# Gated linear attention: three coarse levels written into one PSUM slot, so that five slots instead of seven are masked and summed

## The chip, the core and the metric

The kernel runs on one core of a Trainium2 chip. Its time is the device time of one execution, in microseconds, from the start of the program to its end. A time is given as the median of several executions; here 1 us is 0.022% of the whole.

## What is computed

The program is a stack of two mixer layers and then a second block, which holds three recurrent branches and an MLP. The change touches only `gated_linear_attention`, which the first two branches of the second block call: branch a with 8 heads (key and value width 128), branch b with 4 heads (key width 128, value width 256), over 1024 positions in chunks of 64.

```python
def step(state, inp):                      # one chunk of 64 positions, per head
    b = jnp.cumsum(gi, axis=-2)            # log decay per key channel
    o_inter = einsum('bhck,bhkv->bhcv', qi * jnp.exp(b), state)
    ...                                    # a[i, j] = sum_k q_ik k_jk exp(b_ik - b_jk) for j <= i
    o = o_inter + jnp.einsum('bhij,bhjv->bhiv', a, vi)
    state = jnp.exp(b_last)[..., None] * state + einsum('bhck,bhcv->bhkv', ki * jnp.exp(b_last - b), vi)
```

The matrix `a` is 64 x 64 and lower triangular. The decay inside the exponent differs for each key channel, so `a` is no plain product of q and k. A pair (i, j) is charged to a level instead: at level l (0 to 5) the chunk is cut into blocks of 2 * 2^l positions, and the pairs whose j lies in the first half of a block and whose i lies in its second half belong to level l. For those pairs the decay can be split at the middle of the block, and a product of two scaled operands gives it. The diagonal is a seventh term, the plain product of q and k.

## The kernel before, in words

`gated_linear` works on pairs of chunks: one step m (0 to 95; 12 heads times 8) is 128 positions of one head, two chunks of 64. For each step and level there is an operand `X[:, ..., lev, :]` (128 channels x 128 positions), in which the first half of each block holds scaled k and the second half scaled q. These are the parts of a step, with the engine that does them:

- TensorE, `exponents` (L2391): sums of log decays as products, into `g_px`; ScalarE, `exps` (L2187): their exponentials, into `g_X`. They run 12 steps ahead. GpSimd (L2361) and VectorE, `state_factors` (L2287, L2289, L2291), multiply k and q in, for four steps at a time.
- TensorE, `level_products(m)` (L2409): for each of the six levels and both chunks X.T @ X, a 64 x 64 product, and the seventh product of k and q. The seven results of a chunk stand side by side in one PSUM bank, `g_pa`, as 7 x 64 = 448 columns; chunk 0 lies in partitions 0 to 63, chunk 1 in 64 to 127.
- VectorE, `mask(m)`: one multiplication of the 448 columns with 0/1 masks into `g_products` (L2295), then one reduction over the seven into `g_am`, 64 columns (L2299).
- TensorE, `turn_k(m + 1)` (L2420), ScalarE, `take_k` (L2195): k turned, and taken out of PSUM. TensorE, `state_products(m)` (L2432), VectorE, `states(m)` (L2313, L2315): the new state.
- TensorE, `outputs(m)` (L2446 with the state, L2450 with `g_am` and v); ScalarE (L2243, L2244) takes the result out and sums its squares.
- Once per head there is preparation of a later head: TensorE `turn_decay` (L2380), ScalarE L2159, L2162, L2165 (each change of function loads a table), L2179 and L2171, VectorE L2258, L2264 and `decay_rest` (L2269, `g_ltL`).

The order of each engine's work is written out by hand, and semaphores are waited for in that order. On TensorE a round is

```python
for m in range(M):
    if m + 1 < M:
        level_products(m + 1)
    if m + 2 < M:
        turn_k(m + 2)
    for p in exps_at(m):
        exponents(p)
    ...                              # turn_decay of a later head at one m of eight
    if m + 1 < M:
        state_products(m + 1)
    outputs(m)
```

`outputs(m)` waits for the mask and state of its own m, which VectorE did a round earlier, for ScalarE's copy of the output before it, and for `take_k(m + 2)`. `level_products(m + 1)` waits for `mask(m)`'s multiplication, which frees the bank. A TensorE instruction uses the whole array (128*128 in the profile's rows) or a part of it, by the rows and columns that it needs: 128*64 for the 64-column products, 64*64 for L2450. For fp32 operands each product is two passes, each with a weight load of its own.

Of the kernel before, what the change touches and what calls it, by code (L numbers as in the profile page):

```python
# [20 lines left out]
P = 128  # L21
# [1977 lines left out]
def gated_linear(C):  # L1999
# [3 lines left out]
    LV = 6  # L2003
    NB = LV + 2
    TC = 64
    NP = SEQ // P
    M = H * NP
    HP = NP // 2
    NH = H * 2
    RING = 4  # L2010
    SR = 6
    first = lambda n: n < A_HEADS
    width = lambda n: VA if first(n) else VB
    at = lambda m: (m // NP, m % NP)
    half_of = lambda m: m // HP
    in_loads = [16 * (n // 3 + 1) + 16 * sum(1 for j in range(n % 3, n + 1, 3) if not first(j)) for n in range(H)]
    with ExitStack() as st:
        sb = lambda n, s, dt=F32: st.enter_context(nc.sbuf_tensor(f"g_{n}", s, dt))
        sem = lambda n: nc.alloc_semaphore(f"g_{n}")
        z = sb("z", [P, 2, SEQ])  # L2020
        q = sb("q", [P, 3, SEQ])
        k = sb("k", [P, 3, SEQ])
        v = sb("v", [P, 2, NP, VB])
        lt = sb("lt", [P, 2, SEQ])
        ltT = sb("ltT", [P, 2, NP, P], F32R)
        ltL = sb("ltL", [P, 2, NP, P], F32R)
        X = sb("X", [P, RING, NB, HP * P])
        el = sb("el", [P, RING, NP])
        masks = sb("masks", [P, LV + 1, TC])
        sums = sb("sums", [P, NB * TC])  # L2030
        sums_r = sb("sums_r", [P, NB * TC], F32R)
        products = sb("products", [P, LV + 1, TC])
        am = sb("am", [P, 2, TC])
        kd = sb("kd", [P, 2, P])
        S = sb("S", [P, SR, VB])
# [6 lines left out]
        pa = st.enter_context(nc.psum_tensor("g_pa", [P, CH], F32))  # L2042
        pko = st.enter_context(nc.psum_tensor("g_pko", [P, CH], F32))
        pv = st.enter_context(nc.psum_tensor("g_pv", [P, 2, CH], F32))
        levels = pa[:, 0:(LV + 1) * TC].rearrange("p (l t) -> p l t", t=TC)
        pkd = pko[:, 0:P]
        pS = lambda c, dv: pv[:, c, 0:dv]
        po = lambda dv: pko[:, P:P + dv]
# [318 lines left out]
        def _(pe):  # L2367
# [26 lines left out]
            def level_products(m):  # L2394
                n, p = at(m)
                hf, j = half_of(m), m % HP
                if j == 0:
                    pe.wait_ge(s_X, hf + 1)
                if m >= 1:
                    pe.wait_ge(s_pm, m)  # L2400
                for lev in range(LV + 1):
                    for c in range(2):
                        if lev < LV:
                            t = slice(j * P + c * TC, j * P + (c + 1) * TC)
                            a = b = X[:, hf % RING, lev, t]
                        else:
                            t = slice(p * P + c * TC, p * P + (c + 1) * TC)
                            a, b = k[:, n % 3, t], q[:, n % 3, t]
                        mm = pe.matmul(levels[c * TC:(c + 1) * TC, lev, :], a, b, start=True, stop=True)  # L2409
                mm.then_inc(s_A, 1)  # L2410

            def turn_k(m):
# [45 lines left out]
            for p in range(4, 8):  # L2458
                exponents(p)
            pe.wait_ge(s_zero, 1)  # L2460
            level_products(0)
            turn_k(0)
            turn_k(1)
            state_products(0)
# [7 lines that stand above are left out]
                for a, i in head_prep(m):  # L2472
                    if i == 5:
                        turn_decay(a)
# [3 lines that stand above are left out]
# [1456 lines left out]
def tables():  # L3934

    import numpy as np
    f = np.float32
    out = {"t_ident": np.eye(P, dtype=f)}
    for name, n in (("t_dft_x", SEQ), ("t_dft_c", CTX)):
        jk = np.outer(np.arange(n), np.arange(n)) % n  # L3940
        ang = 2 * np.pi * jk / n
        out[name] = (np.stack([np.cos(ang), np.sin(ang)]) / np.sqrt(n)).astype(f)
    ang = 2 * np.pi * (np.outer(np.arange(QK), np.arange(QK)) % QK) / QK
    chan = np.zeros((2, P, P))
    for o in (0, QK):
        chan[0, o:o + QK, o:o + QK] = np.cos(ang) / np.sqrt(QK)
        chan[1, o:o + QK, o:o + QK] = -np.sin(ang) / np.sqrt(QK)
    out["t_chan"] = chan.astype(f)
    out["t_nyq"] = ((1.0 - 2.0 * (np.arange(P) % 2)) / np.sqrt(SEQ)).astype(f)[:, None]
    out["t_flip"] = np.ascontiguousarray(np.eye(P, dtype=f)[::-1])  # L3950
    band = np.zeros((P, 5, 4, P))
    L = 4 * P
    for g, w in enumerate(WINDOWS):
        full = np.zeros((L, L))
        for t in range(L):
            a, b = max(t - w // 2, 0), min(t + w - w // 2 - 1, L - 1)
            full[a:b + 1, t] = 1.0 / (b - a + 1)
        full -= np.eye(L)
        for kind, (r, c) in enumerate(((0, 0), (1, 1), (3, 3), (0, 1), (1, 0))):
            band[:, kind, g, :] = full[r * P:(r + 1) * P, c * P:(c + 1) * P]  # L3960
    out["t_band"] = band.astype(f)
    t = np.arange(SEQ)
    half = QK // 2
    inv = (10000.0 ** (-np.arange(0, half, 2, dtype=f) / half)).astype(f)
    r, c = (t // 64).astype(f)[:, None] * inv, (t % 64).astype(f)[:, None] * inv
    ang = np.concatenate([r, r, c, c], axis=1).astype(np.float64)
    sign = np.tile(np.repeat([-1.0, 1.0], QK // 4), 2)
    out["t_rope"] = np.stack([np.cos(ang), np.sin(ang) * sign]).astype(f)

    i = np.arange(CK)  # L3970
    out["t_causal"] = (i[:, None] <= i[None, :]).astype(f)
    tc = 64
    i = np.arange(tc)
    decay = np.zeros((tc, 8, tc))
    lv64 = np.zeros((tc, 7, tc))
    for q in range(6):
        sz = 1 << q
        for t in range(tc):
            mid = t // (2 * sz) * 2 * sz + sz - 1
            decay[:, q, t] = ((i > t) & (i <= mid)) | ((i > mid) & (i <= t))  # L3980
        lv64[:, q, :] = ((i[:, None] // (2 * sz)) == (i[None, :] // (2 * sz))) & ((i[:, None] // sz) % 2 == 0) & ((i[None, :] // sz) % 2 == 1)
    decay[:, 6, :] = i[:, None] <= i[None, :]
    decay[:, 7, :] = i[:, None] > i[None, :]
    lv64[:, 6, :] = np.eye(tc)
    out["t_decay"] = np.concatenate([decay, decay]).reshape(P, 8 * tc).astype(f)
    out["t_levels64"] = np.concatenate([lv64, lv64]).astype(f)
    lv64_t = lv64.transpose(2, 1, 0)
    out["t_levels64_t"] = np.concatenate([lv64_t, lv64_t]).astype(f)
    return out
# [77 lines left out]
```

## Time and profile before

| | |
|---|---|
| three executions, us | 4560.57, 4563.6, 4564.49 |
| median, us | 4563.6 |
| span of the profiled execution, us | 4562.1 |
| gated linear attention, first to last level product, us from the start | 2885.9 to 3247.0 |

The profiled execution's own time is not given apart from its span; the median of the three lies 1.5 us over that span. The stage that the change touches takes about 365 us, 8% of the span. In the rows below PE is TensorE's matmul, PEld its weight loads, DVE VectorE, ACT ScalarE, POOL GpSimd.

### The profile page before, as it was taken

What the parts mean: (1) busy time and instruction counts of PE and PEld (TensorE: products, weight loads), DVE (VectorE), ACT (ScalarE), POOL (GpSimd) and SP (SyncE); (2) the same over time, 40 slices, a digit from 0 to 9 for tenths busy, and PEclk for the clock granted to TensorE, in tenths of its full rate; (3) what the DMA queues carried; (4) which work ended last, traced back from release to release, by engine and by line L of the source; (5) the groups of instructions that cost most, each with busy time, mean ns of one, the idle gap of its engine ahead of it and who ended that gap; (6) DMA issues with size and microseconds to landing.
All of it is one profiled execution on the core that took longest, in us unless ns stands there. A gap on an engine that the chain in (4) does not pass through costs nothing. (4 is left out here: it accounts for less than half of the span.)

```text
span 4562.1 us, 66543 instructions
## 1 busy us (share of the span) xinstructions
PE 4115.5 (90%) x26381; PEld 3202.9 (70%) x26381; DVE 2743.6 (60%) x3549; ACT 1845.1 (40%) x3376; POOL 747.8 (16%) x831
## 2 busy tenths in 40 slices
PE   7999889889988979999999999688689968999997
PEld 1888667668856767888888786465378854788786
DVE  1413777651277756555655654687577756666789
ACT  0312465531145643222222332787566623433533
POOL 0200400020040011000101200576212112222001
PEclk9999999999999989999999999799799989999998
DMA  7434411134331122332323232222301038224232
GB/s 268 163 110 156 145 61 49 55 128 151 111 136 58 49 107 79 102 120 85 128 93 117 95 120 79 66 67 76 112 31 53 25 128 315 88 102 157 103 128 79
DMA packets 257763, 489.79 MB, mean 107 GB/s; under 512 B 33992, under 2 KB 70056, under 8 KB 257212
## 3 DMA queue, kind: packets, MB, share of 16 engines
q1 hardware_dynamic: 257472, 485.80, 30.5%
q8 instruction: 196, 3.21, 0.3%
q14 instruction: 95, 0.78, 0.1%
HBM read 345.74 MB, written 140.00 MB: 106 GB/s over the span
## 5 line engine op out<-in xcount | busy, mean ns | idle before, releaser
L1028 DVE TENSOR_TENSOR p_tl<-spare,p_th 128x1024 fp32r<-128x1024 f32 x156 | 199.4, 1279 | 362.6 <-ACT p_th L900 362.6
L900 ACT CAST p_th<-spare 128x1024 fp32r<-128x1024 f32 x156 | 163.6, 1049 | 570.4 <-PE p_ps L852 570.4
L316 PE MATMUL p_ps<-p_wh,hi 128*128 128x512 f32 x896 | 352.7, 394 | 5.8 <-DVE p_wl L484 5.8
L316 PE MATMUL p_ps<-p_wl,hi 128*128 128x512 f32 x896 | 350.6, 391 | 0.0
L316 PE MATMUL p_ps<-p_wh,lo 128*128 128x512 f32 x896 | 350.5, 391 | 0.0
L852 PE MATMUL p_ps<-p_th,p_xh 128*128 128x512 f32 x784 | 310.6, 396 | 2.0 <-DVE p_tl L1028 2.0
L852 PE MATMUL p_ps<-p_th,p_xl 128*128 128x512 f32 x784 | 310.3, 396 | 0.0
L852 PE MATMUL p_ps<-p_tl,p_xh 128*128 128x512 f32 x784 | 310.3, 396 | 0.0
L852 PE MATMUL p_ps<-p_xh,p_th 128*128 128x512 f32 x672 | 266.2, 396 | 1.0 <-DVE p_tl L1028 1.0
L852 PE MATMUL p_ps<-p_xl,p_th 128*128 128x512 f32 x672 | 265.3, 395 | 0.0
L852 PE MATMUL p_ps<-p_xh,p_tl 128*128 128x512 f32 x672 | 264.1, 393 | 0.0
L484 DVE TENSOR_TENSOR p_wl<-p_raw,p_wh 128x2048 fp32r<-128x2048 f32 x40 | 91.5, 2292 | 243.0 <-ACT p_wh L408 243.0
L979 POOL TENSOR_TENSOR p_stg<-p_stg,onorm 128x512 f32<-128x512 f32 x48 | 75.8, 1610 | 789.8 <-ACT p_stg L911 789.8
L316 PEld LDWEIGHTS p_ps<-p_wh,hi 128*128 128x128 f32 x896 | 169.4, 189 | 41.4 <-DVE p_wl L484 6.5
L316 PEld LDWEIGHTS p_ps<-p_wh,lo 128*128 128x128 f32 x896 | 169.3, 189 | 35.8
L316 PEld LDWEIGHTS p_ps<-p_wl,hi 128*128 128x128 f32 x896 | 169.5, 189 | 34.7
L408 ACT CAST p_wh<-p_raw 128x2048 fp32r<-128x2048 f32 x40 | 76.2, 1910 | 255.7 <-PE p_ps L316 248.3
L1782 ACT COPY a_pT<-a_ps 128x512 f32<-128x512 f32 (+1 forms) x200 | 96.1, 510 | 195.6 <-PE a_ps L1717 193.8
L852 PEld LDWEIGHTS p_ps<-p_th,p_xh 128*128 128x128 f32 x784 | 147.6, 188 | 38.3 <-DVE p_tl L1028 3.1
L1729 PEld LDWEIGHTS a_ps<-v,a_pT 128*128 128x128 f32 x1312 | 163.3, 199 | 14.6 <-ACT a_pT L1782 10.1
L852 PEld LDWEIGHTS p_ps<-p_th,p_xl 128*128 128x128 f32 x784 | 147.6, 188 | 35.4
L1729 PE MATMUL a_ps<-v,a_pT 128*128 128x128 f32 x1312 | 166.6, 284 | 6.5 <-ACT a_pT L1782 6.5
(485 smaller groups left out, 10551.4 us busy)
## 6 DMA issues: line engine op xcount, KB each, us to landing
spare<-w_in SPq DMA_DIRECT2D x56, 1024.0 KB, 5.5
p_raw<-w_in SPq DMA_DIRECT2D x40, 1024.0 KB, 5.9
pn_dram<-p_stg SPq DMA_DIRECT2D x128, 256.0 KB, 2.1
p_dram<-p_stg SPq DMA_DIRECT2D x112, 256.0 KB, 2.1
m_w<-w_mod SPq DMA_DIRECT2D x12, 2048.0 KB, 11.5
pt_dram<-p_stg SPq DMA_DIRECT2D x96, 256.0 KB, 2.2
zm_ogm<-pn_dram SPq DMA_DIRECT2D x48, 512.0 KB, 10.1
zu_raw<-w_up SPq DMA_DIRECT2D x16, 1024.0 KB, 5.4
```

The lines of the kernel that those rows point to most:

```text
L316: mm = pe.matmul(ps[:, u, :], lhsT, rhs, start=(kk == 0 and q == 0), stop=(kk == KD - 1 and q == 2))
L408: act.copy(wh[:, kh], raw[:, kh]).then_inc(s_wh[kh], 1)
L484: dve.tensor_tensor(wl[:, kh], raw[:, kh], wh[:, kh], ALU.subtract).then_inc(s_wl[kh], 1)
L852: mm = pe.matmul(ps[:, bank + j, :], lhsT, rhs, start=(kk == 0 and e == 0), stop=(kk == KH - 1 and e == 2))
L900: act.copy(th[:, g % 2], (R11, T, R21, R12, R22, R11, R21)[i][:, 2 * u:2 * u + 2]).then_inc(s_hi, 1)
L979: pool.tensor_tensor(x, x, gain.unsqueeze(1).to_broadcast([P, CH // n, n]), ALU.mult).then_inc(s_gn, 1)
L1028: dve.tensor_tensor(tl[:, g % 2], (R11, T, R21, R12, R22, R11, R21)[i][:, 2 * u:2 * u + 2], th[:, g % 2], ALU.subtract).then_inc(s_lo, 1)
L1729: mm = pe.matmul(tp(1)[:, 0:P], pT[:, k, :], C.v_sb[:, k0 + k, h * DV:(h + 1) * DV], start=(k == 0), stop=(k == nk - 1))
L1782: act.copy(pT[:, first:first + count, :].rearrange("p a b -> p (a b)"), tp(q % 2)[:, 0:count * P]).then_inc(s_tc, 1)
```

## The change

Slots 0, 1 and 2 of the bank still hold levels 0, 1 and 2. Slot 3 takes levels 3, 4 and 5 one after another. Level 3 is written whole (64 x 64 for each chunk), then level 4 overwrites only the entries that belong to it: two 16 x 16 blocks per chunk, at partitions 0 and 32 of the chunk's 64. Level 5 overwrites its own 32 x 32 block. Slot 4 holds the product of k and q. The mask of slot 3 is the sum of the three old masks. VectorE then multiplies and sums 5 x 64 = 320 columns. Products of 16 and 32 columns are addressed in the program as parts of 128 x 32 of the array, at column positions 0, 32, 64 and 96.

```diff
+    NSL, SHARED = 5, 3
...
-        masks = sb("masks", [P, LV + 1, TC])
+        masks = sb("masks", [P, NSL, TC])
...
-        products = sb("products", [P, LV + 1, TC])
+        products = sb("products", [P, NSL, TC])
...
-        levels = pa[:, 0:(LV + 1) * TC].rearrange("p (l t) -> p l t", t=TC)
+        levels = pa[:, 0:NSL * TC].rearrange("p (l t) -> p l t", t=TC)
...
-                for lev in range(LV + 1):
+                for lev in range(SHARED + 1):
                     for c in range(2):
-                        if lev < LV:
-                            t = slice(j * P + c * TC, j * P + (c + 1) * TC)
-                            a = b = X[:, hf % RING, lev, t]
-                        else:
-                            t = slice(p * P + c * TC, p * P + (c + 1) * TC)
-                            a, b = k[:, n % 3, t], q[:, n % 3, t]
-                        mm = pe.matmul(levels[c * TC:(c + 1) * TC, lev, :], a, b, start=True, stop=True)
+                        x = X[:, hf % RING, lev, j * P + c * TC:j * P + (c + 1) * TC]
+                        pe.matmul(levels[c * TC:(c + 1) * TC, lev, :], x, x, start=True, stop=True)
+                for lev in range(SHARED + 1, LV):
+                    sz = 1 << lev
+                    for b in range(0, TC, 2 * sz):
+                        for c in range(2):
+                            x = X[:, hf % RING, lev, j * P + c * TC:j * P + (c + 1) * TC]
+                            pe.matmul(levels[c * TC + b:c * TC + b + sz, SHARED, b + sz:b + 2 * sz], x[:, b:b + sz], x[:, b + sz:b + 2 * sz],
+                                      start=True, stop=True)
+                for c in range(2):
+                    t = slice(p * P + c * TC, p * P + (c + 1) * TC)
+                    mm = pe.matmul(levels[c * TC:(c + 1) * TC, NSL - 1, :], k[:, n % 3, t], q[:, n % 3, t], start=True, stop=True)
                 mm.then_inc(s_A, 1)
...
-    out["t_levels64"] = np.concatenate([lv64, lv64]).astype(f)
+    shared = np.concatenate([lv64[:, 0:3], lv64[:, 3:6].sum(1, keepdims=True), lv64[:, 6:7]], axis=1)
+    out["t_levels64"] = np.concatenate([shared, shared]).astype(f)
```

On TensorE, one round in the middle of a head stands so before (x12 is twelve matmuls in a row; the sizes are those of the output):

```order
L2432 MATMUL g_pv<-g_v,g_kd 128x128 x2
L2446 MATMUL g_pko<-g_S,g_X 64x128 x2
L2450 MATMUL g_pko<-g_v,g_am 64x128 x2
L2409 MATMUL g_pa<-g_X 64x64 x12
L2409 MATMUL g_pa<-g_q,g_k 64x64 x2
L2420 MATMUL g_pko<-ident,g_X 128x128
```

The same round after:

```order
L2438 MATMUL g_pv<-g_v,g_kd 128x128 x2
L2452 MATMUL g_pko<-g_S,g_X 64x128 x2
L2456 MATMUL g_pko<-g_v,g_am 64x128 x2
L2405 MATMUL g_pa<-g_X 64x64 x8
L2411 MATMUL g_pa<-g_X 16x16 x4
L2411 MATMUL g_pa<-g_X 32x32 x2
L2415 MATMUL g_pa<-g_q,g_k 64x64 x2
L2426 MATMUL g_pko<-ident,g_X 128x128
```

Four of the fourteen 64 x 64 products have gone and six small ones have come, between the full-size levels and the product of k and q. Nothing else moves on TensorE.

On VectorE, two rounds before, with a step of `state_factors` between them:

```order
L2289 TENSOR_TENSOR g_X<-g_X,g_q 128x512
L2295 TENSOR_TENSOR g_products<-g_pa,g_masks 128x448
L2299 TENSOR_REDUCE g_am<-g_products 128x64
L2315 SCALAR_TENSOR_TENSOR g_S<-g_S,g_el,g_pv 128x128 x2
L2291 TENSOR_TENSOR g_X<-g_X,g_k 128x512
```

And after:

```order
L2290 TENSOR_TENSOR g_X<-g_X,g_q 128x512
L2296 TENSOR_TENSOR g_products<-g_pa,g_masks 128x320
L2300 TENSOR_REDUCE g_am<-g_products 128x64
L2316 SCALAR_TENSOR_TENSOR g_S<-g_S,g_el,g_pv 128x128 x2
L2292 TENSOR_TENSOR g_X<-g_X,g_k 128x512
```

The order is the same; the multiplication goes over 320 columns instead of 448, and the reduction sums five values into each of its 64 instead of seven.

## Rows read from the trace of the kernel before

**Rows 1.** The head of the page, then the tile view of `g_pa`: ns min/median/max, first and last start.

```profile
span 4562.1 us, 66543 instructions
...
L2409 PEld LDWEIGHTS g_pa<-g_X x2304: 132/138/231, 2885.9 to 3247.0; 128*64 128x64 f32 x192
```

**Rows 2.** Windows: us busy (instructions) on PE, PEld, DVE, ACT, POOL; clock; DMA.

```profile
2885.00:3250.00 365.00, 311.17 (x4366) 213.05 (x4366) 288.74 (x468) 267.05 (x631) 239.98 (x309) 0.97 0.21 67
...
2965.00:3005.00 40.00, 32.70 (x502) 24.07 (x503) 33.45 (x55) 31.14 (x78) 30.47 (x40) 1.00 0.18 54
...
3085.00:3125.00 40.00, 33.23 (x464) 24.50 (x464) 31.76 (x53) 29.65 (x72) 27.67 (x37) 0.91 0.22 67
...
3205.00:3245.00 40.00, 39.06 (x525) 22.74 (x519) 33.43 (x54) 21.09 (x69) 19.75 (x27) 1.00 0.11 36
```

**Rows 3.** Groups by line of the stage: busy us, mean ns; idle us before, its releaser.

```profile
L2299 DVE TENSOR_REDUCE g_am<-g_products 128x64 f32<-128x448 f32 x96 | 90.4, 941 | 8.7
...
L2295 DVE TENSOR_TENSOR g_products<-g_pa,g_masks 128x448 f32<-128x448 f32 x96 | 59.5, 619 | 29.1 <-PE g_pa L2409 28.1
```

**Rows 4.** Timeline of the step m = 27, weight loads: start, us, what, count, idle before.

```profile
2994.87 0.19 PEld L2450 LDWEIGHTS g_pko<-g_v,g_am 64*64 64x64 f32 x4 [0.17 <-issue]
2995.24 0.78 PEld L2409 LDWEIGHTS g_pa<-g_X 128*64 128x64 f32 x24 [0.17 <-issue]
2995.93 0.20 PEld L2409 LDWEIGHTS g_pa<-g_q,g_k 128*64 128x64 f32 x4
2996.20 0.14 PEld L2420 LDWEIGHTS g_pko<-ident,g_X 128*128 128x128 f32 x1
```

**Rows 5.** The same step's matmuls.

```profile
2995.24 0.92 PE L2409 MATMUL g_pa<-g_X 128*64 128x64 f32 x24
2995.99 0.29 PE L2409 MATMUL g_pa<-g_q,g_k 128*64 128x64 f32 x4
```

**Rows 6.** Timeline round a 32-column product elsewhere in the program, weight loads.

```profile
1795.09 0.19 PEld L760 LDWEIGHTS p_ps<-p_xh,p_xl 128*128 128x128 f32 x1
1795.32 0.11 PEld L813 LDWEIGHTS p_ps<-p_xh,narrow_hi 128*32 128x32 f32 x1
```

**Rows 7.** Groups by line, VectorE in the whole program: what columns cost.

```profile
L1059 DVE TENSOR_TENSOR p_stg<-p_U,p_ps 128x512 f32<-128x512 f32 x208 | 132.4, 682 | 10.0 <-issue 8.4 <-PE p_ps L852 1.6
...
L1832 DVE TENSOR_REDUCE a_mc<-a_ps 128x2 f32<-128x512 f32 x72 | 49.3, 684 | 13.3 <-PE a_ps L1684 12.9 <-issue 0.2
...
L2854 DVE TENSOR_TENSOR d_MT<-d_ps,d_DB 128x1024 f32<-128x1024 f32 x8 | 9.8, 1224 | 9.2 <-PE d_ps L3022 9.0
```

**Rows 8.** Timeline of VectorE after the step m = 27.

```profile
2996.32 0.62 DVE L2295 TENSOR_TENSOR g_products<-g_pa,g_masks 128x448 f32<-128x448 f32 x1 [0.84 <-PE g_pa L2409]
2997.04 0.94 DVE L2299 TENSOR_REDUCE g_am<-g_products 128x64 f32<-128x448 f32 x1
2997.89 0.78 DVE L2315 SCALAR_TENSOR_TENSOR g_S<-g_S,g_el,g_pv 128x128 f32<-128x128 f32 x2
2998.86 0.53 DVE L2287 COPY g_el<-g_X 128x8 f32<-128x8 f32 x1 [0.19 <-issue]
2999.46 1.13 DVE L2289 TENSOR_TENSOR g_X<-g_X,g_q 128x512 f32<-128x512 f32 x1
3000.52 1.21 DVE L2269 TENSOR_TENSOR g_ltL<-g_px,g_ltT 128x1024 fp32r<-128x1024 f32 x1
```

**Rows 9.** Timeline of TensorE: the waits inside one head, in order of time.

```profile
2986.55 0.44 PE L2446 MATMUL g_pko<-g_S,g_X 128*64 128x128 f32 x4 [1.14 <-issue]
...
2989.34 0.30 PE L2420 MATMUL g_pko<-ident,g_X 128*128 128x128 f32 x1 [1.02 <-ACT spare L2244]
...
3001.87 0.50 PE L2391 MATMUL g_px<-g_sums_r,g_ltT 64*128 64x512 f32 x2 [1.26 <-DVE g_ltL L2269]
...
3008.75 0.44 PE L2446 MATMUL g_pko<-g_S,g_X 128*64 128x128 f32 x4 [0.26 <-issue]
```

**Rows 10.** The last wait of TensorE for VectorE in the stage.

```profile
3220.15 0.70 PE L2432 MATMUL g_pv<-g_v,g_kd 64*128 64x256 f32 x4 [0.75 <-DVE g_S L2315]
```

## The prediction, made before the changed kernel ran

> **What bounds the kernel now.** I first read the page and the tile view of `g_pa`, for where the touched stage lies: it fills 2885 to 3250 us of a span of 4562.1 us, and nothing outside it changes [rows 1]. Then the windows. Over the stage TensorE's matmuls are busy 311 of 365 us, VectorE 289, ScalarE 267. In the middle (2965 to 3005) VectorE's 33.45 us of 40 and TensorE's 32.70 are level; near the end (3205 to 3245) TensorE is busy 39.06 of 40 [rows 2]. Busy shares don't say who sets the pace, so I went through the timeline of all 96 steps, from the last output of the stage back, and asked at each wait which engine had been late.
>
> The eight steps of a head (29.1 us in the heads with width 128) hold four waits of TensorE [rows 9]. Two, of 1.14 and 1.02 us, are for ScalarE, which loads tables and prepares a later head in those steps: the first for `take_k`, the second for the copy that frees the output bank. The third, 1.26 us, is for VectorE's `g_ltL`. The fourth, 0.26 us, is again for `take_k`. Between the waits TensorE runs without a gap, and then everything in its queue sets the time. A level product counts if it stands in such a stretch with no later wait to swallow it, or if the work that is waited for starts from it. In steps 24 to 31 these are four of eight: 26, 27, 29 and 31. Steps 24, 25 and 28 have 1.14, 1.02 and 1.26 us of slack before the next wait, step 30 has 0.26. Step 27 counts by way of VectorE: its mask starts once the products are done (0.84 us of waiting), and then mask, sum, states, `g_el`, `g_X` and `g_ltL` follow in one row until TensorE gets on [rows 8].
>
> The same count over the stage: 5 in head 0, 4 in each of heads 1 to 7, 3 in head 8, 4 in head 9, and in heads 10 and 11, where TensorE is nearly without a gap [rows 2], 13 of 16. That is 53 of 96 steps. In 9 of them (one per head from 1 to 9) the way on leads through VectorE's mask. Late in head 10 TensorE waits once more for VectorE, 0.75 us, behind three masks in a row [rows 10].
>
> **What the change removes on VectorE.** The multiplication loses 128 of 448 columns. Multiplications of 1024 and 512 columns take 1224 and 682 ns [rows 7], 1.06 ns a column, so it falls by 0.135 us from 0.619 [rows 3]. The sum takes 0.941 us [rows 3]. A reduction of 512 columns into two values takes 0.684 [rows 7], as long as the multiplication of 512, so 448 in few groups would cost 0.616 at the same price a column; the other 0.325 come from the 64 short groups. If that is a price per output, it stays, and the sum falls by 0.134 us; if it is a price per value read (0.72 ns more each), the fall is 0.134 + 128 * 0.72 ns = 0.226. I take 0.16, nearer to the first, since a group has to be closed whatever its length. Together 0.30 us a step (0.27 to 0.36), 29 us of VectorE's busy time over 96 steps. Of this only what lies on the path counts. The nine masks that TensorE waits behind give 9 * 0.30 = 2.7 us.
>
> **What it does on TensorE.** The levels of a step, from their first weight load to that of `turn_k`, take 2995.24 to 2996.20, 0.96 us [rows 4]. The 24 passes of the six levels (12 pairs: two chunks side by side in the two halves of the array) take 0.75 us [rows 5]. The first pair costs about 0.05 more, having no weights loaded ahead, so a pair takes (0.75 - 0.05) / 12 = 0.058. From the start of the two q-k pairs to the first load of the next form is 2995.99 to 2996.20, 0.21 [rows 4, 5]: two pairs are 0.116, and 0.09 are lost in changing from 128*64 to 128*128. The same shows as 0.17 us of idle weight loading before L2450 and before L2409, with nothing to wait for [rows 4]. A change of the used part of the array thus costs 0.09 + 0.05 = 0.14 us. The new products lie in parts of 128 x 32, between products of 128 x 64: two more changes, 0.28 us.
>
> The Trainium skill has this as a rule, and it speaks against the change: "TensorEngine Tiling (Array Packing)", section Key Properties, says that a change of tiling mode, not of the tile alone, drains TensorE. By that rule the two changes are paid; rows 4 agree with it.
>
> One place disagrees. Where the program goes from 128*128 to 128*32, the first load of the narrow form starts 0.23 us after the one before it [rows 6], the time of the 512-column matmul and no more: no change is paid there. That is from the whole array and not from halves, and to a lone part at position 0. I keep it as a rival.
>
> Levels 4 and 5 cost four pairs now, 4 * 0.058 = 0.23 us. In their place come twelve passes of 16 or 32 columns. Side by side in four parts, each part has at most four in sequence; scaled from 0.058 at 64 columns, and not under 0.02, they take 2 * 0.02 + 2 * 0.03 = 0.10. If the passes can't be issued faster than today's average, 28 passes in 0.81 us, 0.029 each, they take 0.35. I take 0.13, near the low end, since the loads ahead of a drained array are queued by then. So a step's levels grow by 0.28 + 0.13 - 0.23 = 0.18 us; the bounds are 0.15 and 0.40 with the changes paid, and -0.13 and +0.12 without them.
>
> The Trainium skill bears on the upper bound: "TensorE: Matmul & The Clock Gate", section on the 56 ns gap, has a floor of about 25 ns between starts. By an estimate from that page twelve passes take 0.30 us, the growth is 0.35, and the sum below would be +15 us. No row here shows such small products side by side.
>
> **What lies beside other work.** In the 43 steps that don't count, 0.18 us more goes into TensorE's waits: the smallest is 0.26 us. `turn_k`, and behind it `take_k` on ScalarE, come 0.18 us later, which matters only where the step counts anyway. The mask starts 0.18 us later and is 0.30 shorter, so VectorE is ahead by 0.12 in each. The wait of head 10 [rows 10] is 0.75 us, and three longer levels before it eat 0.54 of that: about 0.3 us is gained. The mask table is loaded before the stage needs it, so its smaller transfer is worth nothing.
>
> **The sum.** 53 * 0.18 = +9.5; two of these steps (near 3091 and 3121 us) run at the lower of TensorE's two clocks, which takes the mean of their window to 0.91 [rows 2], and pay it twice, +0.4; masks on the path -2.7; head 10 -0.3; first mask -0.1. This is +6.8 us, put at +7. Against the profiled span of 4562.1 it gives 4569; the three runs' median lies 1.5 us above that span, so the forecast is 4570.6 us, +0.15%. A measurement of this kernel tells about 0.2% (9 us) from no change.
>
> **Rivals.**
> - *The changes of form are not paid* (as in rows 6). A step's levels shrink by 0.13: 53 * -0.13 = -6.9, with -2.7, the whole 0.75 of head 10 and -0.1: -10.5 us, 4553, faster. The sign turns once a change costs under 0.08 us; a gain of over 0.2% needs it to cost nothing and the twelve passes at most 0.12. For it: one place in the trace. Against it: each of the other changes of form of a step. Chance 0.22.
> - *Small passes are issued one by one, and the changes are paid.* +0.40 a step: 53 * 0.40 = 21.2; the 0.26 us waits no longer cover it in ten steps, +1; less 3: +19 us, 4583, slower. For it: 0.029 us is the shortest average here. Against it: passes in different parts start together. Chance 0.15.
> - *Neither changes paid nor passes fast:* +0.12 a step, 6.4 - 3.2 = +3 us, 4567. Chance 0.08.
> - *VectorE sets the pace*, as its 33.45 of 40 us might say: 96 * 0.30 = -29 us, 4535. Against it: three of four waits of a head aren't for it [rows 9]. Chance 0.04.
> - *My forecast:* 0.51, with its own range from +3 to +12 us (4566.5 to 4575.5).
>
> **How the numbers follow.** Faster by over 0.2%: about two thirds of the first rival, as -10.5 is close to the bound, and VectorE's: 0.19. Slower: the second rival, and a quarter of my own case, above +9: 0.28. The rest, 0.53, within 0.2%. The range takes in the first rival and nearly the second: 4552 to 4580.
>
> **What the profile after should show.** The multiplication at 0.48 us, the sum at 0.71 to 0.81. Idle weight loading of about 0.17 us before the first L2411 and again before L2415; from the first L2405 load to that of L2426 1.14 us in place of 0.96. A whole head at about 29.1 + 4 * 0.18 - 0.3 = 29.5 us. In heads 10 and 11 each step without a wait longer by 0.18. The wait for `g_ltL` shorter by about 0.5 us, ScalarE's waits shorter by what the levels grew. I am wrong if the changes to 128 x 32 are free, if the small passes queue up one behind another, or if ScalarE turns out to follow the longer levels, so that its waits don't shrink.

## The result and the profile after

| | before | after |
|---|---|---|
| median, us (15 executions each) | 4563.44 | 4571.43 |
| span of the profiled execution, us | 4562.1 | 4564.2 |
| levels of the stage, first to last start, us | 361.2 | 367.3 |

The ratio is 1.0021, 95% interval 1.0013 to 1.0028: the change costs 9.6 us (5.9 to 12.8), where +7 was forecast. The medians are 8.0 us apart. The profiled execution of after is the fastest of its 15, with the highest granted clock (0.961 over the kernel, mean of the 15: 0.9589), so its trace may show less than the change costs on average.

The head of the page after, and the tile view of `g_pa` (columns as in rows 1):

```profile
span 4564.2 us, 67311 instructions
...
L2405 PE MATMUL g_pa<-g_X x1536: 222/222/368, 2881.2 to 3248.0; 128*64 128x64 f32 x192
L2411 PE MATMUL g_pa<-g_X x1152: 176/190/241, 2882.2 to 3248.2; 128*16 128x16 f32 x192
L2415 PE MATMUL g_pa<-g_q,g_k x384: 222/270/369, 2882.5 to 3248.5; 128*64 128x64 f32 x192
```

From 2881.2 to 3248.5 the levels take 367.3 us, 6.1 more than before [rows 1]. The stage began 4.7 us earlier in this execution, though the code ahead of it is the same. Over the kernels below its start lies anywhere from 2877.7 to 2890.8. A single span therefore can't be compared within 10 us, but the stage can: a second profile of the kernel before gave 361.7.

VectorE by line of the stage, which answers to rows 3:

```profile
L2300 DVE TENSOR_REDUCE g_am<-g_products 128x64 f32<-128x320 f32 x96 | 68.8, 717 | 8.7
L2296 DVE TENSOR_TENSOR g_products<-g_pa,g_masks 128x320 f32<-128x320 f32 x96 | 46.8, 487 | 50.0 <-PE g_pa L2415 49.6
```

The multiplication falls by 132 ns (forecast 135), the sum by 224 ns (forecast 160; 226 if the price is per value read). VectorE is busy 34 us less in the stage, and the stage is longer.

The step m = 28 in TensorE's weight loads, to set beside rows 4 (step 27 of after, at 2991.58, has the same lengths):

```profile
2995.66 0.55 PEld L2405 LDWEIGHTS g_pa<-g_X 128*64 128x64 f32 x16 [0.17 <-issue]
2996.27 0.19 PEld L2411 LDWEIGHTS g_pa<-g_X 128*16 128x16 f32 x12
2996.50 0.20 PEld L2415 LDWEIGHTS g_pa<-g_q,g_k 128*64 128x64 f32 x4
2996.76 0.14 PEld L2426 LDWEIGHTS g_pko<-ident,g_X 128*128 128x128 f32 x1
```

From 2995.66 to 2996.76 are 1.10 us, against 0.96 [rows 4]. The eight full pairs would take 0.46 us and the next form comes after 0.61: the rest is the first pair and a change of form. The forecast was 1.14, with 0.17 us of idle weight loading before L2411 and before L2415. That sign did not come: the loading sits idle for 0.06 and 0.04 us there. The time of a change is seen from the start of one form to the start of the next, not as idle loading.

The waits of TensorE in the same head, as in rows 9:

```profile
2982.73 0.44 PE L2452 MATMUL g_pko<-g_S,g_X 128*64 128x128 f32 x4 [1.00 <-issue]
2985.53 0.30 PE L2426 MATMUL g_pko<-ident,g_X 128*128 128x128 f32 x1 [0.88 <-ACT spare L2245]
...
2994.92 0.44 PE L2452 MATMUL g_pko<-g_S,g_X 128*64 128x128 f32 x4 [1.03 <-issue]
2998.06 0.50 PE L2392 MATMUL g_px<-g_sums_r,g_ltT 64*128 64x512 f32 x2 [0.96 <-DVE g_ltL L2270]
```

The waits for ScalarE give up 0.14 each (1.14 to 1.00, 1.02 to 0.88), as forecast: there the longer levels are free. The wait at 2994.92 has its like before, in a line that rows 9 left out:

```profile
2998.58 0.44 PE L2446 MATMUL g_pko<-g_S,g_X 128*64 128x128 f32 x4 [1.18 <-issue]
```

So a head holds five such waits and not four; this one, for `take_k` (which ends at 2998.48), covers the levels of step 27, which count by way of VectorE only. It gives up 0.15. The wait for `g_ltL` falls from 1.26 to 0.96, by 0.30 where about 0.5 was forecast. I laid the starts of the levels of all 96 steps beside those of before; the period of a step runs from its first level product to that of the next step. In 36 steps the period grew by 0.146 us (5.25 us), in four of head 11 by 0.09 (0.35). The steps behind VectorE's `g_ltL` in heads 1 to 4 fell by 0.15 to 0.24 (-0.72), two at the end of head 10 by 0.80, the first two by 0.21. That makes +3.9 us, and the last step's own levels add 0.14. The other 1.9 come from seven steps in or right behind a stretch in which one of the two kernels ran at the lower clock. The windows of after show the first such stretch (columns as in rows 2):

```profile
2990.00:3030.00 40.00, 33.74 (x538) 23.98 (x539) 30.12 (x55) 30.85 (x76) 29.86 (x39) 1.00 0.18 54
3030.00:3070.00 40.00, 36.76 (x521) 25.83 (x521) 26.73 (x51) 30.02 (x72) 28.37 (x37) 0.87 0.17 54
```

The timeline of TensorE there:

```profile
3041.76 0.44 PE L2452 MATMUL g_pko<-g_S,g_X 128*64 128x128 f32 x4 [0.99 <-issue]
...
3042.50 0.69 PE L2405 MATMUL g_pa<-g_X 128*64 128x64 f32 x16
...
3044.56 0.45 PE L2426 MATMUL g_pko<-ident,g_X 128*128 128x128 f32 x1 [0.88 <-ACT spare L2245]
...
3047.76 1.12 PE L2405 MATMUL g_pa<-g_X 128*64 128x64 f32 x16
...
3054.75 0.69 PE L2405 MATMUL g_pa<-g_X 128*64 128x64 f32 x16
```

Right after two waits, 0.99 and 0.88 us, the same sixteen passes take 1.12 us instead of 0.69: TensorE is at 1.2 in place of 2.4 GHz, for two steps. The periods of steps 41 and 42 are 5.26 and 6.99 us where before has 3.90 and 4.06, and a later wait gives 1.03 back: +3.3 us. A stretch is named here by the last step that it reaches. Before has two, of 3.4 us each, at steps 53 and 61, in both of its profiles, and none at 42. After has one of 10.2 us at 42 and one of 3.4 us at 61; the one at 53 is missing, which gives 1.2 us back.

### The profile page after: what moved, and what is told of

It reads as the page before. It is cut to its first block and busy times, and to the rows that moved or that the text cites. A ratio compares the mean times of both kernels' runs of the same rounds, so it can differ in the third digit from the quotient of the medians.

```text
span 4564.2 us, 67311 instructions
## 1 busy us (share of the span) xinstructions
PE 4124.2 (90%) x26765; PEld 3199.1 (70%) x26765; DVE 2713.0 (59%) x3549; ACT 1846.7 (40%) x3376; POOL 750.2 (16%) x831
## 5 line engine op out<-in xcount | busy, mean ns | idle before, releaser
L852 PEld LDWEIGHTS p_ps<-p_tl,p_xh 128*128 128x128 f32 x784 | 147.1, 188 | 35.7
```

The costliest lines, as they stand in the source:

```text
L852: mm = pe.matmul(ps[:, bank + j, :], lhsT, rhs, start=(kk == 0 and e == 0), stop=(kk == KH - 1 and e == 2))
```

## The experiments

All kernels, against the runs of before made beside them. "Step" is the period of a step that waits for nothing: m = 37, and m = 39 for the two kernels ending in `_filled`, whose step 37 holds filler. "Stage" is the levels from first to last start, "falls" the stretches at the lower clock between steps 8 and 90 (the stage's start and end aside), with their time in all. Cost is the ratio less 1, times 4563.

| kernel | step | falls | at 1.2 GHz, us | stage | ratio (95%) | cost, us |
|---|---|---|---|---|---|---|
| before | 2.83 | 2 | 6.8 | 361.2 | | |
| before_again | 2.83 | 2 | 6.8 | 361.7 | 1.0004 (0.9995 to 1.0014) | +1.8 |
| after | 2.98 | 2 | 13.6 | 367.3 | 1.0021 (1.0013 to 1.0028) | +9.6 |
| tensor_only | 2.98 | 3 | 23.8 | 373.3 | 1.0039 (1.0026 to 1.0053) | +17.8 |
| vector_only | 2.83 | 2 | 6.8 | 356.4 | 0.9990 (0.9981 to 0.9999) | -4.6 |
| small_last | 2.83 | 5 | 34.0 | 364.7 | 1.0010 (1.0001 to 1.0019) | +4.6 |
| two_more_changes | 3.25 | 1 | 6.8 | 382.8 | 1.0070 (1.0056 to 1.0083) | +32 |
| no_small | 2.63 | 8 | 44.2 | 366.1 | 1.0007 (0.9998 to 1.0016) | +3.2 |
| small_twice | 3.10 | 2 | 13.6 | 375.3 | 1.0030 (1.0018 to 1.0041) | +13.7 |
| after_filled | 2.98 | 1 | 6.8 | 386.0 | 1.0053 (1.0039 to 1.0066) | +24 |
| small_last_filled | 2.83 | 1 | 6.8 | 380.4 | 1.0050 (1.0037 to 1.0064) | +23 |
| after_fill_waits | 2.98 | 1 | 6.8 | 366.3 | 1.0005 (0.9996 to 1.0014) | +2.3 |
| small_last_fill_waits | 2.83 | 2 | 10.2 | 358.2 | 0.9990 (0.9981 to 0.9999) | -4.6 |
| before_fill_waits | 2.83 | 2 | 6.8 | 361.2 | 0.9998 (0.9989 to 1.0007) | -0.9 |

Everything but ratio and cost comes from one profiled execution of each kernel. What the other executions did is seen in their granted clock over the whole kernel. Its mean is 0.9573 for small_last and 0.9574 for tensor_only, against 0.9606 for the runs of before beside them; 0.9564 for no_small and 0.9574 for two_more_changes, against 0.9603; 0.9602 for small_last_fill_waits and 0.9607 for after_fill_waits, against 0.9603. The standard error of such a difference is 0.0003 to 0.0009, and 0.001 is 9 us more or less at the lower clock.

**before_again.** No edit.

> The kernel before, unchanged. It shows how far a second profile of the same kernel moves. Theory 1 (the eight microseconds between the kernels are the plain sum over the steps whose levels count): 0 against the runs of before, within 2 us, and the stage from the second step's first level product to the last output takes 353.5 us, within 1.5. Theory 2 (part of the difference is where TensorE's granted clock falls): the stretches at the lower clock in the stage lie where they lay, at steps 53 and 61 and not at steps 42 to 45; if they wander from run to run, the stage moves by 2 to 4 us with them, and a single pair of profiles says nothing about them.

The stage is 0.5 us longer; both stretches at the lower clock lie at the same steps (53 and 61) in both profiles, so they aren't the accident of one execution; two profiles don't show that they never move.

**tensor_only.**

```diff
-    NSL, SHARED = 5, 3
+    NSL, SHARED = 7, 3
```

The rest of the edit keeps the product of k and q in slot 4 and sets the masks of slots 5 and 6 to zero.

> The change's products on TensorE, while VectorE still masks and sums 448 columns: slots 5 and 6 keep finite values that only the first step writes, under masks of zero. Theory 1 (each step's levels are 0.145 us longer, and 53 steps count): 53 * 0.145 = +7.7 us against before, and no gain from VectorE, so +8. Theory 2 (the longer levels also move the stretches at the lower clock): +11 or more, with a stretch at the lower clock between steps 42 and 45. Rival 3 (the measured +8 to +10 comes from something else than TensorE's levels): under +4.

+17.8 us (12 to 24), stage +12.1: the first theory's +8 is too little, and the stretch that the second asked for is there. The 39 steps that grew by 0.146 and four by 0.09 give 6.0 us. The eight steps in or right behind the three stretches at the lower clock (42, 53 and 61) add 7.4, and waits that got shorter take 1.5 back. What TensorE lost is real, and the clock more than doubles it.

Where the waits got shorter says what the shorter masks did in after, for here the masks are as long as before. At the end of head 10 the same 0.80 us go: the wait of 0.75 for VectorE [rows 10] is swallowed by the longer levels alone. The steps behind `g_ltL` in heads 1 to 4 fall by 0.13 to 0.22, nearly as in after. Without the stretches the levels grow by 4.5 us to step 95, in after by 3.9: the masks saved about half a microsecond net there. One line tells why that was so little; it is the copy `g_el` at step 27, which took 0.53 us before [rows 8]:

```profile
2994.98 0.25 DVE L2288 COPY g_el<-g_X 128x8 f32<-128x8 f32 x1 [0.19 <-issue]
```

The next experiment says what it waits for.

**vector_only.**

```diff
-                dve.tensor_tensor(products[:], levels, masks[:], ALU.mult)
+                dve.tensor_tensor(products[:], levels[:, 0:5], masks[:], ALU.mult)
```

> Before's products on TensorE, all seven levels of them, while VectorE masks and sums 5 slots only: level 5 and the diagonal are left out of the result by one mask table of levels 0 to 4, so the output is not that of the reference. Theory 1 (VectorE's 0.356 us a step counts in nine masks, once in head 10, and in the first step): 9 * 0.356 + 0.7 + 0.1 = -4.0 us against before. Rival (VectorE sets the pace more widely than the chain says): 96 * 0.356 = -34 us, or anything under -10.

-4.6 us (-9 to -0.5), stage -4.8, as the first theory says; VectorE doesn't set the pace more widely. But the gain is not nine times 0.36. In heads 1 to 5 the step behind `g_ltL` falls by 0.68 to 0.77, in heads 6 and 7 by next to nothing; two steps at the end of head 10 give 0.98. The second half of the 0.7 is no mask. It is the small copy `g_el`, and GpSimd's operations beside it tell why. VectorE in after (first row) and, below it, GpSimd:

```profile
2994.99 0.58 DVE L2288 COPY g_el<-g_X 128x8 f32<-128x8 f32 x1 [0.19 <-issue]
...
2994.80 0.74 POOL L2362 TENSOR_TENSOR g_X<-g_X,g_k 128x256 f32<-128x256 f32 x1
2995.49 0.74 POOL L2362 TENSOR_TENSOR g_X<-g_X,g_q 128x256 f32<-128x256 f32 x1
```

And the same place in small_last, which has vector_only's times there:

```profile
2997.05 0.19 DVE L2288 COPY g_el<-g_X 128x8 f32<-128x8 f32 x1 [0.19 <-issue]
...
2996.48 0.73 POOL L2362 TENSOR_TENSOR g_X<-g_X,g_q 128x256 f32<-128x256 f32 x1
2997.16 0.74 POOL L2362 TENSOR_TENSOR g_X<-g_X,g_k 128x256 f32<-128x256 f32 x1
```

A copy of 8 columns takes 0.17 us with GpSimd at rest and up to 0.79 beside it. It ends when GpSimd's current operation has ended (2995.54 and 2995.57; 2997.21 and 2997.24). In the traces of after and small_last 33 of the 48 copies take longer than 0.18 us, and each of them ends 0.024 to 0.032 us behind an operation of GpSimd. Where it falls in GpSimd's row of 0.7 us decides between 0.19 and 0.58. This also settles the sum of step 28: longer levels +0.145, mask and sum -0.356, `g_el` +0.05 (0.53 to 0.58) make -0.16 in after, as measured; in tensor_only +0.145 and -0.28 make -0.13. The Trainium skill, "SBUF — State Buffer", section "Who interferes with whom", says that a copy on VectorE can take the port pair that it shares with GpSimd, and that whoever comes second then waits for the other's whole instruction. The traces agree.

**small_last.** The product of k and q ahead of the small products (shortened):

```diff
 for lev in range(SHARED + 1): ...            # full products
+for c in range(2): ...                       # k and q
 for lev in range(SHARED + 1, LV): ...        # small products, then turn_k
-for c in range(2): ...                       # k and q
```

> The changed kernel with the product of k and q put ahead of the small products, which then stand last, right before the turn of k, which uses the whole array. One change of form fewer a step (128*64 to 128*32 to 128*128, where it was 128*64 to 128*32 to 128*64 to 128*128). Theory 1 (each change of form costs 0.14 us): the levels of a step shrink from 1.11 to about 0.97 us, as long as before, and the whole is 53 * 0 - 4 = -4 us against before, 12 us under the changed kernel. Rival (a step pays for the small products and not for the changes): nothing moves, +8 to +9 us against before, as the changed kernel. If the change from 128*32 to the whole array is free, as one place of the trace of before has it in the other direction: -9 us.

The weight loads of its step m = 28:

```profile
2997.86 0.55 PEld L2405 LDWEIGHTS g_pa<-g_X 128*64 128x64 f32 x16 [0.17 <-issue]
2998.32 0.20 PEld L2408 LDWEIGHTS g_pa<-g_q,g_k 128*64 128x64 f32 x4
2998.59 0.19 PEld L2414 LDWEIGHTS g_pa<-g_X 128*16 128x16 f32 x12
2998.82 0.14 PEld L2426 LDWEIGHTS g_pko<-ident,g_X 128*128 128x128 f32 x1
```

2997.86 to 2998.82 are 0.96 us, before's length. The theory of the change of form holds to the hundredth: one less, 0.14 less. By the third case, a free change from 128*32 to the whole array, the levels would have been shorter than before's; they are not. The other direction, from the whole array to 128*32 [rows 6], no run tests. Yet the whole is +4.6 us and not -4. The clock took it, as the windows show and, for all 11 executions, the mean of 0.9573 against 0.9606:

```profile
2910.00:2950.00 40.00, 35.66 (x600) 25.79 (x598) 31.74 (x59) 32.62 (x79) 32.95 (x43) 1.00 0.15 43
2950.00:2990.00 40.00, 33.66 (x516) 23.97 (x516) 28.86 (x54) 31.42 (x70) 24.66 (x32) 0.91 0.28 90
2990.00:3030.00 40.00, 34.37 (x536) 24.37 (x532) 28.78 (x52) 29.86 (x74) 31.34 (x40) 0.91 0.19 57
3030.00:3070.00 40.00, 35.49 (x559) 25.25 (x551) 29.25 (x54) 31.20 (x78) 27.69 (x36) 0.91 0.15 48
3070.00:3110.00 40.00, 33.86 (x515) 23.92 (x506) 27.77 (x52) 31.24 (x70) 23.68 (x33) 0.89 0.24 77
```

There are five stretches, at steps 21, 34, 42, 50 and 58. The last four make 3.90 and 4.06 into 5.26 and 5.30 or a little less. Outside the stretches small_last and vector_only have the same times step by step; all that sets their stages 8.3 us apart are the stretches and the waits behind them.

**two_more_changes.** Shortened:

```diff
-for lev in range(SHARED + 1): ...
-for lev in (4, 5): ...
+for lev in (0, 1, 3): ...        # full
+small(4); full(2); small(5)
```

> The changed kernel with level 2's full products moved in between the small products of level 4 and those of level 5. The products are the same; a step has two changes of form more (128*64, 128*32, 128*64, 128*32, 128*64). Theory 1 (a change costs 0.14 us wherever it stands): the levels of a step take 1.11 + 0.28 = 1.39 us, a step that waits for nothing takes 3.26 in place of 2.98 us, and the whole is 53 * 0.28 = 15 us over the changed kernel, +24 us against before. Rival 1 (the passes cost, the changes don't): no change against the changed kernel, +9. Rival 2 (a change costs only where the array is also reloaded with long products behind it): +0.05 to +0.10 a step, +12 to +14 against before.

```profile
3012.96 0.43 PEld L2405 LDWEIGHTS g_pa<-g_X 128*64 128x64 f32 x12 [0.17 <-issue]
3013.46 0.13 PEld L2411 LDWEIGHTS g_pa<-g_X 128*16 128x16 f32 x8
3013.62 0.20 PEld L2416 LDWEIGHTS g_pa<-g_X 128*64 128x64 f32 x4
3013.89 0.14 PEld L2422 LDWEIGHTS g_pa<-g_X 128*32 128x32 f32 x4
3014.07 0.20 PEld L2426 LDWEIGHTS g_pa<-g_q,g_k 128*64 128x64 f32 x4
3014.34 0.14 PEld L2437 LDWEIGHTS g_pko<-ident,g_X 128*128 128x128 f32 x1
```

1.38 us for 1.39 expected, and the step grows by 0.27: 0.135 a change. The rivals are out. The kernel's +32 us (26 to 38) is more than the 21.6 of its profiled stage. Its executions have a mean clock of 0.9574 against 0.9603, so the other 4 us or more are probably time at the lower clock too; this one profile doesn't show where.

**no_small.** The loop of the small products is left out, and with it levels 4 and 5 of the result.

> The changed kernel without its small products: levels 4 and 5 are left out of the result, and no change to 128*32 is left. Theory 1: the levels lose four pairs of seven times two against before, 4 * 0.058 = 0.23 us, so a step that waits for nothing takes 2.60 us in place of before's 2.83; 53 * -0.23 - 4.7 = -17 us against before. Theory 2 (TensorE's longer waits bring stretches at the lower clock, as they did with the small products last, where each such stretch cost about 2 us net in four heads): part of this is lost, and the whole is -5 to -12 us, with more heads holding steps of 5.3 us where 3.9 and 4.1 are usual.

A step takes 2.63 us, 0.35 less than after's and 0.20 less than before's. The whole is not 17 us faster, nor 5 to 12: it is +3.2 us, stage +4.9. Each of heads 1 to 8 has a stretch at the lower clock. Three of its windows:

```profile
2990.00:3030.00 40.00, 33.87 (x393) 23.55 (x395) 27.34 (x50) 28.06 (x69) 30.94 (x39) 0.87 0.25 77
3030.00:3070.00 40.00, 32.86 (x415) 22.90 (x411) 31.07 (x56) 31.20 (x78) 26.87 (x35) 0.91 0.13 41
3070.00:3110.00 40.00, 32.99 (x410) 23.00 (x412) 28.27 (x54) 32.27 (x73) 25.81 (x36) 0.91 0.22 68
```

The second theory was right in its direction, and I had its size too small.

**small_twice.**

```diff
-for lev in range(SHARED + 1, LV):
+for lev in (*range(SHARED + 1, LV), *range(SHARED + 1, LV)):
```

> The changed kernel with its six small products done twice. Theory 1 (side by side they take 0.10 us): the levels of a step take 1.11 + 0.10 = 1.21 us, a step that waits for nothing 3.08 in place of 2.98 us, and 53 * 0.10 = +5.3 us over the changed kernel by steps alone; with fewer stretches at the lower clock (theory 2, as more work on TensorE had only one) about +2 us over it, +11 us against before. Rival (twelve small passes are issued one by one, 0.35 us, and the changes of form cost less instead): a step grows by 0.35 us, +18 us over the changed kernel.

```profile
3010.91 0.55 PEld L2405 LDWEIGHTS g_pa<-g_X 128*64 128x64 f32 x16 [0.17 <-issue]
3011.52 0.30 PEld L2411 LDWEIGHTS g_pa<-g_X 128*16 128x16 f32 x24
3011.87 0.20 PEld L2415 LDWEIGHTS g_pa<-g_q,g_k 128*64 128x64 f32 x4
```

From the first small load to the next form are 0.35 us, where after has 0.23. A step takes 3.10 us: twelve small passes more cost 0.12 us, 0.010 each. They run side by side; the rival (0.35) is out. The Trainium skill's "TensorE: Matmul & The Clock Gate", section on the 56 ns gap, has a floor of about 25 ns between starts; by an estimate from it the twelve would have taken 0.30. The traces do not agree where passes go to different parts of the array: in step 28 of after the first four start 6 to 7 ns apart. So do the two passes of each pair of 64 columns in before, which the trace of before could have told me.

**Filler, first try.** Four-pass products of level 0 into a bank with no reader, 12, 12 and 6 of them for both chunks:

```diff
+def filler(m, p, products):
+    free_slot(x_slot[p])
+    for _ in range(products):
+        for c in range(2): ...       # px[...] <- X0.T @ X0, 64 x 64
```

> The changed kernel with filler on TensorE ahead of its three waits in each of heads 1 to 7: 12, 12 and 6 pairs of 64 x 64 products of level 0 (0.7, 0.7 and 0.35 us) into the bank half that the next exponents will overwrite, with no reader. Theory 2 (TensorE falls to the lower clock after its idle time there, and each such stretch costs 1 to 4 us): no lower clock in the steps 13 to 63; the stage from the second step on takes about 355 us, +1.6 against before and -4.6 against the changed kernel; the whole is +2 to +3 us against before. Rival (the stretches at the lower clock have nothing to do with the idle time): they stay, and the whole is +9 us or more, as the filler only adds work.

> The order with the small products last, with the same filler. Theories 1 and 2 together: each head gains 0.7 us against before from VectorE's shorter masks, the levels are as long as before's, and the stretches at the lower clock are gone, before's own two (1.1 us each) too: -4.9 - 2.2 - 1.3 = -8.4 us against before, under both kernels. Rival (the stretches at the lower clock stay): +3 us against before, as without filler. If the filler is too long for the waits, each head grows by what it overruns: up to +0.3 us a head, -6 us in all.

Both expectations failed on time, +24 and +23 us, through two mistakes of mine. A product of both chunks is four passes, so twelve took 1.57 us and not 0.7. And each filler stood one step behind the wait that it was meant for, where it is plain added work. Still one thing shows: with TensorE busier, one stretch at the lower clock is left in each, where after had two and small_last five, and the mean clock is 0.9602 and 0.9600 against before's 0.9603.

**Filler inside the waits.** Six products ahead of the outputs of a head's last step (seven in small_last_fill_waits and before_fill_waits), five ahead of the next turn of k (six in before_fill_waits):

```diff
+if 8 <= m < 64 and m % 8 == 7:      # in outputs(m), ahead of its waits
+    filler(m, m + 13, 6)
...
+if 8 <= m < 72 and m % 8 == 2:      # in turn_k(m), ahead of its waits
+    filler(m, m + 10, 5)
```

> The changed kernel with filler inside two of TensorE's waits of a head, sized to fit: six 64 x 64 products for both chunks (0.8 us) in the wait of 1.00 us ahead of the outputs of each head's last step, and five (0.65 us) in the wait of 0.88 us ahead of the turn of k that comes next. Theory 2 (stretches at the lower clock follow where TensorE has done too little): the stretch at steps 42 and 43 goes, -3.3 us in the stage, and nothing is delayed; the stage from the second step on takes 356.4 us or less against before's 353.55, and the whole is +3 us against before. Rival (the clock falls for another reason, the filler of the earlier runs changed it by accident): the stretches stay and the whole is +8 us. If the filler delays what is waited for, each head grows, as with the filler in the wrong places.

> The order with the small products last, with filler inside the same two waits (seven products, 0.9 us, in 1.14 us; five, 0.65 us and a change of form, in 1.03 us). Theories 1 and 2: the five stretches at the lower clock, worth 8.3 us together, go or nearly go; the stage from the second step on takes 346 to 349 us against before's 353.55, and the whole is -5 to -7 us against before. Rival: the stretches stay, +3 us.

TensorE in small_last_fill_waits, the two waits:

```profile
3042.00 1.04 PE L2402 MATMUL g_px<-g_X 128*64 128x64 f32 x28
3043.21 0.44 PE L2465 MATMUL g_pko<-g_S,g_X 128*64 128x128 f32 x4 [0.17 <-issue]
...
3044.90 0.80 PE L2402 MATMUL g_px<-g_X 128*64 128x64 f32 x20
3046.00 0.30 PE L2437 MATMUL g_pko<-ident,g_X 128*128 128x128 f32 x1 [0.30 <-ACT spare L2245]
```

The filler fits: 0.17 and 0.30 us of waiting are left, the periods of these steps stay 3.90 and 4.06, and nothing is delayed. Its windows, where small_last had 0.91 and 0.89:

```profile
2990.00:3030.00 40.00, 35.48 (x602) 25.82 (x601) 30.87 (x56) 31.48 (x76) 32.51 (x41) 1.00 0.22 66
3030.00:3070.00 40.00, 37.25 (x646) 27.21 (x644) 31.34 (x58) 34.01 (x81) 30.80 (x40) 1.00 0.18 55
3070.00:3110.00 40.00, 36.35 (x634) 26.64 (x634) 28.17 (x53) 30.88 (x74) 26.64 (x36) 1.00 0.34 107
```

The stretches at 34, 42, 50 and 58 are gone; that at 21 stays (behind waits without filler, 1.18 and 0.58 us), and one appears at 61. The stage is 6.5 us shorter than small_last's for more work on TensorE, and the whole is -4.6 us (-9 to -0.5) against before, the fastest version with a right result in this study. Its interval and small_last's (+0.5 to +9) don't overlap, and the mean clock of its executions is back at 0.9602. After with filler loses its stretches at 42 and 61 and comes to +2.3 us; but it has one at 53 (5.97 and 4.49 us), as before has, and the one at the start of the stage lies later and costs 0.7 us more, so its stage falls by 1.0 us only, not by the 3.3 expected. That the times fall by 7.3 us this one profile doesn't explain; the mean clock of the executions, 0.9607 against after's 0.9589, says that time at the lower clock went in the others too.

**before_fill_waits.**

> The kernel before with filler inside the same two waits (seven products in 1.14 us, six in 1.02 us). It tells whether the filler or the order with the small products last is what made the last version 4 us faster than before. Theory: before's own two stretches at the lower clock (steps 53 and 61, 1.1 us each) follow another wait, of 1.7 us or more, which gets no filler; they stay or move, and the stage is 353.5 us, within 2.2, as before: 0 to -2 us. Rival (filler in the waits is worth something by itself, in any order): -4 us or more, and the small products last are worth nothing.

Stage 361.2, cost -0.9 us (-5 to +3). Filler by itself does nothing for the kernel before, which had no stretch behind these waits. So the last version's gain seems to need both: the shorter masks without a longer step, and the clock held. That the clock had to be held is clear of noise (small_last against small_last_fill_waits). That the masks add to the filler is not: -0.9 (-5 to +3) and -4.6 (-9 to -0.5) overlap, and it rests on the stages, 361.2 and 358.2 us.

## Why the forecast was right

It was right in sign and size, and its main mechanism held: changes of form lengthen each step, only steps on the path count, and VectorE's 34 us are worth next to nothing. The terms were off, in part against each other, and that the sum comes out near the measured one is partly luck:

- **Growth of a step:** 0.145 us for 0.18, just under the lower bound of 0.15. The change of form costs 0.135 (two_more_changes) to 0.148 (small_last) for 0.14; the twelve passes 0.10 to 0.12 (small_twice) for 0.13. By no_small, all that came in costs 0.35 a step (forecast 0.41) and the four pairs that went saved 0.20 (forecast 0.23). One by one the parts come to 0.37 to 0.42 and not 0.35; what the pieces share stays open. The rival without a price for the changes fell with small_last, the one with passes issued one by one with small_twice. The third rival, free changes and slow passes, had +0.12 a step, nearer to 0.145 than my 0.18; it fell with both. The Trainium skill's "TensorEngine Tiling (Array Packing)", section Key Properties, has TensorE drained at a change of mode. The traces show a price at each of these changes and agree.
- **How often it counts:** head 3 took 29.37 us, 0.29 more than before: four steps of 0.145, less 0.356 for one shorter mask, plus 0.05 for `g_el`, are 0.27. The count of four in eight was right. In heads 10 and 11 it was 14 of 16 for 13, four of them by 0.09 us only. My count of the waits themselves was short by one in a head (the 1.18 above), without an effect on the sum.
- **VectorE on the path:** the mask and the sum became 0.356 us shorter, as the sum is priced per value read (1.75 ns each; 224 ns for 128 columns) and not per output. Alone (vector_only) VectorE's part is worth the 4 to 5 us of its theory. Beside the longer levels it is worth about 0.5 us, as after against tensor_only shows without the stretches, a longer `g_el` included; my sum had 3.1. At the end of head 10 I had 0.3 us for the masks: the 0.80 that went there go without them too, because five longer levels in a row, and not three, eat into the wait. In heads 6 and 7 the masks brought nothing. What I had nowhere is the copy `g_el`, which costs 0.53 of the chain in rows 8 and can cost 0.19.
- **The clock:** forecast +0.4, as if the stretches at the lower clock stayed where they were. They did not: +1.9 us in the traces, with a new one of 3.3. This is the cause that the forecast lacked. It stayed hidden because the levels came to 5.6 us for the 9.5 of the sum.

The stage is 6.1 us longer in the traces, the runs say 9.6 (5.9 to 12.8). The profiled execution was the fastest of its kernel, and where the rest lies in the others is not on record. What stays open too is what picks the head in which the clock falls. The stretches at 21, 34, 42, 50 and 58 come behind two waits of 0.6 to 1.4 us some 3 us apart, but not each such pair has one; those of before at 53 and 61 come behind one wait of 2.0 us for `g_ltL`. The length of a step alone doesn't tell it: 8 falls at 2.63 us, 2 or 5 at 2.83, 2 or 3 at 2.98, 2 at 3.10, one at 3.25. Filler in the waits took four of small_last's five away and brought one at 61. That TensorE's work in the waits matters is shown; a rule that would have told the steps is not. The Trainium skill's "TensorE: Matmul & The Clock Gate", section "A second HAM failure mode: psum-queue depth-cycling", has short idle times between groups as a cause of the lower clock, and these traces agree.

## What to carry to other kernels

Count the changes of form (of the used part of the array) in an inner loop before cutting products into small ones: each costs as much as 2.4 pairs of 64-column fp32 products here, and putting the small ones next to a change that exists already makes one of two free. Before pricing work taken from an engine off the path, lengthen the other engine's work alone (as tensor_only does): a wait can be used up by that, and then the saving has nothing left to shorten. On a TensorE that waits a little in every round, look at the granted clock by windows before and after: removing work can lower it, and filler that fits into the waits can pay for itself. Compare the touched stage by the starts of one repeated instruction, as a whole span scatters more than the effect.

## What the runs showed that I had not expected

- Removing work on TensorE made the stage longer: no_small's step is 0.20 us shorter than before's, its stage 4.9 us longer, with eight stretches at the lower clock.
- The stretches at the lower clock came back at the same steps in a second profile of the same kernel (53 and 61), and others came when a step changed by 0.15 us.
- The wait of 0.75 us for VectorE in head 10 [rows 10] goes away when TensorE's levels are made longer and VectorE's work is left as it was.
- An 8-column copy on VectorE takes 0.17 to 0.79 us, as it ends with the operation that GpSimd happens to be in.
- Small fp32 passes in four column parts of the array cost 0.010 us each, about a third of the 0.029 that a 64-column one costs (0.058 a pair).
